# Second tile's RMS factor before the sigmoids, its squares summed singly, weight sums behind the additions to h

## The edit

In the ple stage, the factor of tile 1's norm is made on ScalarE before the first sigmoid instead of after the third, its last statistics matmuls stand behind gate product 0 instead of 2, and VectorE applies it at steps 0 and 2 to 6 instead of 4 to 7. For the norm behind the ple stage, the squares of tile 1 are no longer added by GpSimd: each has a statistics matmul of its own (8 instead of 5), in steps 11 to 15 and behind them. GpSimd issues three weight loads ahead of its first addition. The first product of the feed-forward waits for each chunk of hn alone, for tile 0 too. In the down projection VectorE makes the weight sums of the next quarter behind the additions to h.

```diff
--- before.py
+++ after.py
@@ -58,16 +58,17 @@
 APPLY_AT = {"ffn": {3: (0, 1), 4: (2, 3), 5: (4, 5), 6: (6, 7)},
             "mix": {3: (0, 1, 2), 4: (3, 4), 5: (5, 6), 6: (7,)}}
 APPLY_AT["fin"] = APPLY_AT["mix"]
-PLE_APPLY_AT = {4: (0, 1), 5: (2, 3), 6: (4, 5), 7: (6, 7)}
+PLE_APPLY_AT = {0: (0, 1, 2), 2: (3,), 3: (4,), 4: (5,), 5: (6,), 6: (7,)}
 
 
 
 
 PRESUM = {"ffn": (("bank", 8), ("sbuf", 6)), "ple": (("bank", 6), ("bank", 6)),
-          "mix": (("bank", 8), ("sbuf", 4)), "fin": (("bank", 8), ("sbuf", 4))}
-
-
-STATS_AT = {"ffn": {9: ((0, "sum"),)}, "mix": {10: ((0, "sum"),), 15: ((1, "sum"), (1, 4))}}
+          "mix": (("bank", 8), (None, 0)), "fin": (("bank", 8), (None, 0))}
+
+
+STATS_AT = {"ffn": {9: ((0, "sum"),)},
+            "mix": {10: ((0, "sum"),), 11: ((1, 0),), 12: ((1, 1),), 13: ((1, 2),), 14: ((1, 3),), 15: ((1, 4),)}}
 STATS_AT["fin"] = STATS_AT["mix"]
 STATS_REST = {"ffn": ("sum", 6, 7), "mix": (5, 6, 7), "fin": (5, 6, 7)}
 
@@ -410,8 +411,7 @@
 
             where, m = presum(norm, t)
             if where is None:
-                i = (t * KC + kc) % 4
-                return sqx[i], ("d0", "d1", "f1", "f2")[i]
+                return sqx[kc % 4], ("d0", "d1", "f1", "f2")[kc % 4]
             if kc >= m:
                 return sq16[kc % 2], "d%d" % (kc % 2)
             if where == "bank":
@@ -592,7 +592,7 @@
                         w.wait_ge(*at.when("gcast", n, 2 * m))
                     if kc == 4:
                         w.wait_ge(*at.when("gcast", n, 2 * m + 1))
-                    w.wait_ge(*at.when("hn", norm, t, kc if t == 1 else KC - 1))
+                    w.wait_ge(*at.when("hn", norm, t, kc))
                     i = pe.matmul(ps[:, bank, 0:TT], views[m][("A%d%d" % (r + 1, kc // 4 + 1))][:, kc % 4, :],
                                   hn[:, kc, tl(t)], start=(kc == 0), stop=(kc == KC - 1), skip_group_check=True)
                     if kc == KC - 1:
@@ -717,7 +717,7 @@
                               ("gate", b, L, t, dc))
                         if n >= 3:
                             p_proj(b, L, t, dc)
-                        if n == 2:
+                        if n == 0:
                             for term in ("sum", 6, 7):
                                 norm_stat(("ple", b, L), 1, term)
                         norm_between(norm, t, dc)
@@ -976,6 +976,7 @@
                 square2(3, 1)
 
             def ple(b, L):
+                rstd_of(("ple", b, L), 1)
                 for t in range(2):
                     for dc in range(KC):
                         n = t * KC + dc
@@ -983,9 +984,6 @@
                         sc.activation(out=next_tmp("hp", "ple", b, L, t, dc), in_=ps[:, G_BANK[n % 3], 0:TT],
                                       func=AF.Sigmoid).then_inc(*at.inc("gate", b, L, t, dc))
                         norm_between(after_ple(b, L), t, dc, lambda tt, kk: ("hp", "ple", b, L, tt, kk))
-                        if n == 2:
-                            warm_ln()
-                            rstd_of(("ple", b, L), 1)
 
             w.wait_ge(*at.when("smalls"))
             w.wait_ge(*at.when("const"))
@@ -1332,16 +1330,13 @@
 
                     if q < 3:
                         seed_c()
-                        down_sums(b, L, q + 1, ("S1",))
                         if q > 0:
                             squares((1,) if q == 1 else (2, 3))
                         add(0, 0, base, "P2")
-                        down_sums(b, L, q + 1, ("S2",))
                         add22()
-                        down_sums(b, L, q + 1, ("S3",))
+                        down_sums(b, L, q + 1, ("S1", "S2"))
                         add(0, 1, base + 2, "P3")
-                        if q < 2:
-                            down_sums(b, L, q + 1, ("S4",))
+                        down_sums(b, L, q + 1, ("S3",) if q == 2 else ("S3", "S4"))
                         add(1, 0, base + 1, "P4")
                     else:
                         squares((4, 5))
@@ -1439,17 +1434,16 @@
                 else:
                     uses = []
                 early.update(by_use[use] for use in uses)
-                norm = after_ple(b, L)
+                for use in uses[:3]:
+                    load(by_use[use])
                 for n in range(2 * KC):
                     t, dc = n // KC, n % KC
                     w.wait_ge(*at.when("pm", b, L, t, dc))
                     g.tensor_tensor(out=h[:, dc, tl(t)], in0=h[:, dc, tl(t)],
                                     in1=tmp[tmp_of["hp", "ple", b, L, t, dc]][:], op=ALU.add).then_inc(
                         *at.inc("hp", "ple", b, L, t, dc))
-                    if n < len(uses):
-                        load(by_use[uses[n]])
-                    if 11 <= n < 14:
-                        add_squares(g, w, at, norm, 1, n - 10)
+                    if n + 3 < len(uses):
+                        load(by_use[uses[n + 3]])
                     if n == 7 and L % 2 == 0:
                         mask(b, L + 1)
                     if n == 8 and L % 2 == 0:
```

## The program it belongs to

```python
def rms_norm(x, g):
    var = jnp.mean(x * x, axis=-1, keepdims=True)
    return x * lax.rsqrt(var + RMS_EPS) * g

h = x                                       # (8, 2048, 1024)
for i in range(4):
    hn = rms_norm(h, mix_norm[i])
    h = h + (short_conv_mixer(hn, ...) if i % 2 == 0 else spatial_gating_mixer(hn, ...))
    h = h + swiglu_ffn(rms_norm(h, ffn_norm[i]), ffn_w_gate[i], ffn_w_up[i], ffn_w_down[i])   # width 2816
    gate = jax.nn.sigmoid(rms_norm(h, ple_norm[i]) @ ple_w_gate[i])
    h = h + gate * (p[i] @ ple_w_proj[i])   # p[i]: 256 wide; the stage called "ple"
return rms_norm(h, final_norm)
```

## The kernel as it stood

| what | value |
|---|---|
| median of 3 runs | 2908.2 us (2906.91 to 2908.61) |
| the profiled execution's own time | 2909.07 us, span of its slowest core 2907.5 us |
| TensorE (PE) busy | 2789.8 us, 96% |
| VectorE (DVE) busy | 1964.7 us, 68% |
| ScalarE (ACT) busy | 1367.4 us, 47% |
| GpSimd (POOL) busy | 1036.2 us, 36% |
| mean granted TensorE clock of the cores | 0.982 to 0.986 |
| chain that ended last | PE 76%, DVE 8%, issue 6%, ACT 4%, DMA 3%, POOL 2% |

### Profiler output for the unedited kernel

The page is one execution under the profiler, slowest core; times in us unless marked ns, Lnnn a source line. Parts: engine busy times, 40 slices in busy tenths (PEclk is TensorE's granted clock), DMA queues, the critical chain, the costliest instruction groups (busy, mean ns, idle before and its releaser), DMA issues.

```text
span 2907.5 us, 44372 instructions; the slowest of 8 cores (2900.3 to 2907.5 us)
## 1 busy us (share of the span) xinstructions
PE 2789.8 (96%) x12832; PEld 1248.0 (43%) x12832; DVE 1964.7 (68%) x3104; ACT 1367.4 (47%) x2129; POOL 1036.2 (36%) x916
## 2 busy tenths in 40 slices
PE   7999999999999999999889999999999999999997
PEld 2444444444444444444334444444444444444443
DVE  4678576775568756776556875677665777567765
ACT  3365353634346434562534643446342463436624
POOL 1134262343213434234401343523431134443343
PEclk9999999999999999999989999999999999999998
DMA  9357653677436774456873677546765357844564
GB/s 175 58 154 199 135 94 82 175 212 113 59 78 169 202 131 58 110 174 187 160 116 62 173 199 140 66 102 174 195 103 65 84 175 203 134 50 120 173 170 90
DMA packets 435896, 386.74 MB, mean 133 GB/s; under 512 B 12112, under 2 KB 421840, under 8 KB 435664
## 3 DMA queue, kind: packets, MB, share of 16 engines
q1 hardware_dynamic: 289744, 300.02, 37.0%
q0 software_dynamic: 145920, 83.90, 23.5%
HBM read 459.36 MB, written 8.39 MB: 161 GB/s over the span
## 4 chain that ended last, share of the span: by engine, by line
PE 76%; DVE 8%; issue 6%; ACT 4%; DMA 3%; POOL 2%; DVEq 0%; POOLq 0%; ACTq 0%; SPq 0%
PE ps L579 45%; PE ps L454 26%; PE ps L596 4%; DVE hn L1017 3%; DMA stg<-ffn_w_down 1%; POOL h L1446 1%; ACT hT L769 1%; DVE ps L430 1%; PE ps L471 1%; ACT tmp L983 1%; DMA wbuf<-conv_w_in 1%; DVE tmp L1370 1%; DVE wbuf L1236 1%; DVE h L1071 1%; ACT L983 1%
## 5 line engine op out<-in xcount | busy, mean ns | idle before, releaser
L454 PE MATMUL ps<-hn,wbuf 128*128 128x512 bf16 x3072 | 718.2, 388 | 41.4 <-DVE hn L1017 33.1
L579 PE MATMUL ps<-hn,wbuf 128*128 128x512 bf16 x2560 | 619.1, 379 | 0.0
L454 PEld LDWEIGHTS ps<-hn,wbuf 128*128 128x128 bf16 x3072 | 304.9, 100 | 429.5 <-issue 91.5
L579 PE MATMUL ps<-hT,wbuf 128*128 128x512 bf16 x1920 | 479.6, 379 | 0.0
L579 PEld LDWEIGHTS ps<-hn,wbuf 128*128 128x128 bf16 x2560 | 250.5, 98 | 302.0
L769 ACT ACTIVATE hT<-h 128x512 f32<-128x512 f32 (+1 forms) x352 | 218.3, 627 | 315.6 <-DVE h L1071 91.6
L832 ACT ACTIVATE wbuf<-stg 128x1024 bf16<-128x1024 f32 x352 | 352.4, 1048 | 0.0
L579 PE MATMUL ps<-act,wbuf 128*128 128x512 bf16 x1496 | 335.6, 379 | 7.5 <-DVE h L1325 7.3
L1475 POOL TENSOR_TENSOR wbuf<-wbuf 128x512 bf16<-128x512 bf16 x160 | 193.0, 1207 | 365.4 <-DVE wbuf L1062 365.4
L900 ACT ACTIVATE tmp<-ps 128x512 f32<-128x512 f32 x352 | 200.6, 596 | 199.4 <-DVE act L1248 111.9
L579 PEld LDWEIGHTS ps<-hT,wbuf 128*128 128x128 bf16 x1920 | 187.3, 98 | 227.3 <-issue 4.5
(11 more groups left out here) (94 smaller groups left out, 3031.0 us busy)
## 6 DMA issues: line engine op xcount, KB each, us to landing
stg<-ffn_w_gate SPq DMA_DIRECT2D x176, 512.0 KB, 6.0
stg<-ffn_w_up SPq DMA_DIRECT2D x176, 512.0 KB, 7.5
stg<-ffn_w_down SPq DMA_DIRECT2D x160, 512.0 KB, 6.2
wbuf<-conv_w_in POOLq DMA_DIRECT2D x48, 512.0 KB, 14.7
wbuf<-ple_w_gate POOLq DMA_DIRECT2D x32, 512.0 KB, 14.3
wbuf<-sg_w_in POOLq DMA_DIRECT2D x32, 512.0 KB, 15.4
aT<-xT SPq DMA_DIRECT2D x8, 1024.0 KB, 13.2
wbuf<-conv_w_out POOLq DMA_DIRECT2D x16, 512.0 KB, 8.5
```

The lines of the kernel that those rows point to most:

```text
L454: i = pe.matmul(ps[:, bank, 0:TT], lhs(k), rhs(k), start=(k == 0), stop=(k == n - 1))
L579: i = pe.matmul(ps[:, bank, 0:TT], lhs[:, k, :], rhs[:, k, :], start=(p in ("P1", "P5", "P8") and k == 0), stop=(k == n - 1), skip_group_c ...
```

## Forecast, written ahead of the run

TensorE, busy 96% of the span, was taken as the bound. Eight layers at 7.5 us gave 60 us, plus 5 and 4 made 69, shaded to 63: 2845 us, range 2826 to 2870.

## On the chip

New time over old: 0.9752, so faster.

The changed kernel takes 0.9752 of the time before (95% interval 0.9733 to 0.9771): 2908.4 x 0.9752 = 2836 us, 72 us less. Of its five runs, two had TensorE on one or both dies at a lower clock for the whole execution (3194.99 and 3145.69 us), as some runs of the kernel before also had; the ratio compares the others (2833.93, 2836.26 and 2837.62 us). The forecast was 2845 us, 63 us less.

What follows compares the result with a forecast made beforehand.

Steps and rivals of the forecast that it cites:

- the first stop: Per-layer-embedding stage, 370 to 379 us: second tile's hn chunks come late, 5.0 us lost in each layer; expected to go.
- The second stop: Per-layer-embedding stage, 392 to 401 us: TensorE waits for GpSimd's running sum of squares; 5.0 us lost in each layer.
- the last square: Last of the second tile's single squares: TensorE would still wait for it, about 0.5 us a layer.
- three more matmuls: Added statistics matmuls for the single squares, costing 3 x 0.212 = 0.6 us a layer.
- new wait: TensorE would reach the first single square's matmul before ScalarE has made that square: about 1.4 us lost a layer.
- side terms: Two smaller gains outside the per-layer-embedding stops: 5 us in the first feed-forward product, 4 us from reordering the additions to h.
- discount: Gain shaded from 69 to 63 us: VectorE and ScalarE get little slack between gates; part of the first stop may return.
- finer wait in the first feed-forward product: First product of the feed-forward: the finer wait would remove most of 8.8 us, taken as 5.
- additions to h ahead of the weight sums: VectorE's additions to h put before the weight sums would remove most of 7.3 us, taken as 4.
- strongest way to the other side: TensorE stops after each of gates 11 to 15 at half clock: 10.6 us a layer, 2930 us; chance of slower 0.03.

## Review

### Why the prediction was right, and what was off in it

**Outcome and main cause.** The kernel became 72 us faster (2836 us; forecast 2845, range 2826 to 2870). The main cause is that TensorE no longer stops at step 8 of the 16 gate steps (0 to 15) of the per-layer-embedding stage for the second tile's normalised chunks: with the factor made late again and its chunks two a step, everything else as changed, the kernel took 2878 us, 42 us more, and the stage grew by 40.5 us, 5.1 a layer on average. The forecast had 5.0, read from one layer and taken eight times; by layer and core the stage grew by 3.6 to 6.6, so that it agrees with the average to 0.1 us is in part luck.

**How the late factor made that stop.** Timeline of the kernel before, core 1 (selected lines; start, length):

```profile
359.86 1.28 ACT L789 ACT_TABLE_LOAD   x1
...
361.27 0.64 ACT L796 ACTIVATE ps<-ps,epsr 128x512 f32<-128x512 f32 x1
...
362.60 1.28 ACT L983 ACT_TABLE_LOAD   x1
...
364.60 0.69 DVE L1370 TENSOR_TENSOR tmp<-ps,tmp 128x512 f32<-128x512 f32 x1 [4.99 <-ACT tmp L983]
...
373.34 1.40 DVE L1017 SCALAR_TENSOR_TENSOR hn<-h,smalls_sb,ps 128x512 bf16<-128x512 f32 x2
374.19 0.10 PEld L454 LDWEIGHTS ps<-hn,wbuf 128*128 128x128 bf16 x1 [1.76 <-issue]
374.22 1.25 PE L454 MATMUL ps<-hn,wbuf 128*128 128x512 bf16 x2 [1.48 <-DVE hn L1017]
```

The factor was made between the third sigmoid and the fourth. There ScalarE switched to the table of Ln and back, and VectorE, whose next instruction needed the fourth sigmoid, stood 4.99 us for it. Then it had two chunks of hn (2 x 0.70 us), a multiplication and an addition of squares (0.69 each) in a step, 2.8 us, where TensorE takes 2.16. Its last pair began at 373.34, when TensorE had stood or crept since about 370.3. With the factor early, ScalarE still holds the table of Ln from the first tile's factor: 24 instructions less over 8 layers are two table loads and one warm-up in each. With the early factor and the chunks still two a step, the kernel took 2865 us: so the earlier factor by itself is worth about 13 us, and the spread over steps 0 to 6, which needs it, about 29 more.

The Trainium skill, page "ScalarE: Activation LUTs", section "What ACT_TABLE_LOAD costs", gives about 1283 ns for the load and about 1380 ns more for a drain. The trace agrees with the first (1.28 us) and not with the second: the load starts at 362.60 us, when Exp has just ended (362.58), and the sigmoid starts at 363.90, 1.30 us later. What counts here is the first number.

**Where the size came from.** Part of each stop was not waiting. With the factor late and the chunks bunched again, the waits for hn rose from 6.5 to 32.3 us (medians of the cores), 3.2 us a layer of the 5.1; the rest is mainly the half clock after them (a granted clock of 0.50, eight matmuls in 3.62 us and not 1.89). The forecast took the loss from the stretch as a whole (9.00 us less 19 matmuls at full pace) and not from the list of waits, and so had both. Had it gone by the waits, the first stop would have counted some 26 us and not 40. The Trainium skill, page "TensorE: Matmul & The Clock Gate", section "What's actually happening", has two levels of that clock, 1.2 and 2.4 GHz; the matmul spacings of 0.43 and 0.216 us agree.

**The second stop, the term that was too large.** Forecast: 5.0 us a layer regained where TensorE waited for GpSimd's running sum, less 0.5 for the last square, less 0.6 for three more matmuls and 1.4 for a new wait inside the stage: 4.5 less 2.0 a layer, 20 us in all. With that sum put back alone the kernel took 2850 us, 13 us more; the stages behind it lost 32.3 us (4.0 a layer) and the stage itself gained 19.0 (2.4 a layer).

The new wait was sized well (1.31 us in the list; by the start times the next matmul comes 1.47 late). The forecast read from the trace which square would be late; what that square stands behind is the first tile's Ln and Exp on ScalarE. Moving the matmuls one step later took the wait away and gained 7 us.

The last square was taken at 0.5 us in all layers. In 6 of 8 it is not waited for any more, and a wait of 0.66 to 1.09 us for VectorE to read a projection bank stands there instead, so the term had about the right size and the wrong cause. In the fourth and the eighth layer, behind which the final norm stands, it was too small. There ScalarE loads the table of Ln ahead of the last two squares, and TensorE stands for both of them (changed kernel, core 0, fourth layer):

```profile
1411.52 1.28 ACT L789 ACT_TABLE_LOAD   x1
...
1412.92 0.61 ACT L769 ACTIVATE hT<-h 128x512 bf16<-128x512 f32 x1
...
1413.68 0.38 PE L471 MATMUL ps<-hT,onesD 128*128 128x512 bf16 x1 [2.01 <-ACT hT L769]
1413.80 0.63 ACT L769 ACTIVATE hT<-h 128x512 bf16<-128x512 f32 x1 [0.26 <-POOL h L1442]
...
1414.57 0.38 PE L471 MATMUL ps<-hT,onesD 128*128 128x512 bf16 x1 [0.51 <-ACT hT L769]
```

In the tail, behind the last layer, the single squares gave 2.7 us and not 4.5.

**The side terms were too small, and the discount was not needed.** The finer wait in the first feed-forward product was taken at 5 us and gave 7; the additions to h ahead of the weight sums were taken at 4, and the down stage gained 7. With both, and the load order, put back, the kernel took 2849 us, 13 more. The discount of 6 us from 69 to 63 was for a part of the first stop that might return; nothing in the trace answers to it, for that stop is gone (the stage takes 36.9 us in every layer on core 6, where it took 39.2 to 40.6 on core 1 before). The forecast lies 9 us above the measured time, and 6 of the 9 are that discount. That the 69 come so near to the measured 72 is in part luck: the second stop was put 7 us too high and the side terms 5 us too low. Put back one by one, the parts give 42 + 13 + 13 = 68 us; the other 4 lie within the intervals of these ratios.

**The strongest way to the other side did not happen.** The forecast named one way to a slower kernel, 2930 us: TensorE stops behind each of the gates 11 to 15 for the single squares, at half clock. It stops behind 11 alone, and the granted clock is 1.00 from 370 to 379 us and from 376 to 386 us, where the gates 12 to 15 lie.

**What stays open.** The weight loads issued ahead of GpSimd's first addition were not tried alone; the stage they are issued in is 294.9 us with and without them, and whether they have a share in the 7 us of the down stage is not shown. How the 13 and the 29 us of the two halves of the main part depend on the slowest core was not settled: the stage sums give 17.7 and 22.8 us.

### What to carry to other kernels

When a factor has to be made in the middle of a pipeline that uses another table of ScalarE, look for the place where the engine still holds the needed table, and count what the engines behind it can do per step: VectorE with 2.8 us of work in a 2.16 us step is late in the end even if it starts in time. Size a stop of TensorE by the work done in the stretch, not by its waits, since the slow clock after it can cost as much. A wait that is taken off the path lets TensorE reach the next one earlier: with the single squares' matmuls one step later 12.2 us were gained in one stage, and 4.4 of them lost again in the next.

### What was not expected of the hardware

Short waits differ in what they cost. A single wait of 1.31 us left the granted clock at 1.00; waits of 1.48 and 0.28 us, whose matmuls start 0.66 us apart, were followed by half clock in the experiment with an early factor and bunched chunks (eight matmuls in 3.09 us), and not with the same loss in every layer: on its slowest core the ple stage took 38.4, 39.2 or 40.9 to 41.0 us, and 36.9 in the changed kernel. Why the layers differ was not settled.
